# Scans and gates of a recurrence in turns, and thirteen modulation tiles folded on VectorE

**Trace summary.** One profiled execution on the slowest core, in us unless ns is written; L12 is line 12 of the kernel. 1 busy time (PEld: TensorE's weight loads), 2 busy tenths in 40 slices (PEclk: granted clock), 3 DMA queues, 4 the chain that ended last, 5 costly groups with the idle time before them and its releaser, 6 DMA issues.

```text
span 3240.0 us, 37547 instructions
## 1 busy us (share of the span) xinstructions
PE 3171.5 (98%) x14084; PEld 2513.9 (78%) x14084; DVE 2060.2 (64%) x3455; ACT 1248.9 (39%) x2295; POOL 425.9 (13%) x186
## 2 busy tenths in 40 slices
PE   8999999999999999999999999999999999999999
PEld 7877778878778656767778888888888888888887
DVE  7678354367898899546646896777761455555554
ACT  4365222233223322235433335999982211111111
POOL 0000000014132000000002444333334000000000
PEclk9999999999999999999999999999999999999999
DMA  5243324332242454221122444676867555555553
GB/s 211 59 126 124 102 71 146 121 109 95 72 155 84 143 172 134 72 79 52 59 91 95 133 139 137 176 206 193 219 177 231 205 187 190 188 189 190 187 190 115
DMA packets 285845, 455.77 MB, mean 141 GB/s; under 512 B 148952, under 2 KB 156248, under 8 KB 285280
## 3 DMA queue, kind: packets, MB, share of 16 engines
q1 hardware_dynamic: 150560, 409.84, 37.9%
q10 hardware_dynamic: 135104, 43.52, 6.0%
HBM read 372.01 MB, written 81.26 MB: 140 GB/s over the span
## 4 chain that ended last, share of the span: by engine, by line
PE 91%; DVE 6%; ACT 1%; issue 1%; DMA 0%; POOL 0%; ACTq 0%; DVEq 0%
PE psum L644 91%; DVE wl L1489 1%; ACT wh L1077 1%; DVE yb L1701 0%; DVE psum L1865 0%; DVE trig L1584 0%; DVE lb L1692 0%; DVE st L1942 0%; DVE cs L1699 0%; DVE y L1703 0%; DVE trig L1587 0%; DVE trig L1586 0%; DVE trig L1589 0%; DVE trigw L1588 0%; DVE trigw L1585 0%
## 5 line engine op out<-in xcount | busy, mean ns | idle before, releaser
L644 PE MATMUL psum<-h_hi,wh 128*128 128x512 f32 x2144 | 857.0, 400 | 32.7 <-DVE h_lo L1633 13.2
L1489 DVE TENSOR_TENSOR wl<-ring,wh 128x1024 fp32r<-128x1024 f32 (+2 forms) x322 | 375.7, 1171 | 747.4 <-ACT wh L1077 746.4
L644 PE MATMUL psum<-h_lo,wh 128*128 128x512 f32 x2144 | 849.2, 396 | 0.0
L644 PE MATMUL psum<-h_hi,wl 128*128 128x512 f32 x2144 | 849.2, 396 | 0.0
L1077 ACT ACTIVATE wh<-ring 128x1024 fp32r<-128x1024 f32 (+2 forms) x492 | 504.6, 1027 | 813.5 <-PE psum L644 789.3
L2235 POOL TENSOR_TENSOR wl<-ring,wh 128x1024 fp32r<-128x1024 f32 x170 | 423.0, 2489 | 1784.3 <-ACT wh L1077 1784.3
L644 PEld LDWEIGHTS psum<-h_hi,wh 128*128 128x128 f32 x2144 | 406.4, 190 | 133.1 <-issue 40.6
L644 PEld LDWEIGHTS psum<-h_hi,wl 128*128 128x128 f32 x2144 | 405.8, 189 | 95.8
L644 PEld LDWEIGHTS psum<-h_lo,wh 128*128 128x128 f32 x2144 | 406.3, 190 | 88.5 <-issue 1.7
L644 PE MATMUL psum<-ews_hi,wh 128*128 128x512 f32 x1024 | 404.1, 395 | 0.7 <-ACT ga L1456 0.7
L644 PE MATMUL psum<-ews_hi,wl 128*128 128x512 f32 x1024 | 404.0, 395 | 0.0
(11 more groups left out here) (384 smaller groups left out, 3776.6 us busy)
## 6 DMA issues: line engine op xcount, KB each, us to landing
ring<-tables SPq DMA_DIRECT2D x256, 512.0 KB, 3.6
acts_scratch<-ga SPq DMA_DIRECT2D x128, 256.0 KB, 2.2
gates_scratch<-stage ACTq DMA_DIRECT2D x8, 4096.0 KB, 26.2
abuf<-acts_scratch SPq DMA_DIRECT2D x128, 256.0 KB, 3.8
gbuf<-gates_scratch SPq DMA_DIRECT2D x128, 256.0 KB, 4.0
ring<-w_up SPq DMA_DIRECT2D x44, 512.0 KB, 3.6
ring<-w_modb SPq DMA_DIRECT2D x32, 512.0 KB, 3.6
ring<-w_moda SPq DMA_DIRECT2D x16, 512.0 KB, 5.6
```

The lines of the kernel that those rows point to most:

```text
L644: return nc.tensor.matmul(out, lhsT, rhs, start=first, stop=last, **kw)
L1489: TT(wl, slot(t, 0, size[t]), wh.bitcast(F32), ALU.subtract).then_inc(S("low_by_ve"), 1)
```

**Old kernel.**

| | before |
|---|---|
| median of 3 runs | 3241.24 us (3238.25 to 3242.54) |
| the profiled execution | 3241.85 us, span 3240.0 us |
| PE busy | 3171.5 us (98%) |
| DVE busy | 2060.2 us (64%) |
| ACT busy | 1248.9 us (39%) |
| chain that ended last | PE 91%, DVE 6%, ACT 1%, issue 1% |

**Task.**

```python
m_x = (jax.nn.silu(c) @ w_mod + b_mod).reshape(B, 6, 1, 1024)      # 48 columns of 128
xr = dwconv1d(h @ w_in[:, :1280])                                  # context 256 and x 512 tokens
for direction in (0, 1):                                           # forward, backward
    r = sigmoid(xh @ wa + ba); i = sigmoid(xh @ wx + bx)           # gates, blocks of 256 channels
    log_a = -8.0 * r * softplus(-lam)
    a, bt = exp(log_a), sqrt(-expm1(2.0 * log_a)) * (i * xr)
    h_t = a_t * h_{t-1} + bt_t                                     # scan: context, then x
p = h @ w_in; y_r = gelu(rg) * (y_f + y_b)
y_g = gelu(u) * (w_s @ rmsnorm(gelu(v)) + b_s)
merged = sigmoid(gr) * (y_r @ w_pr) + sigmoid(gg) * (y_g @ w_pg)
x = x + m_x[2] * (merged @ w_out)
h2 = rmsnorm(x) * (1 + m_x[4]) + m_x[3]                            # then the convolutional FFN, m_x[5]
```

**Patch.** VectorE gates units 0 to 4, and then scans unit n and gates unit n+5 in turns. Fourteen modulation tiles stay between the gates. Thirteen others move behind u0 to u6 and pg0 to pg5: VectorE multiplies the tile by silu(c), adds its eight chunks into one, and TensorE sums the partitions with one matmul of 16 columns against ones. Where they are mixed in, the split of weights looks five tiles ahead instead of three. Two semaphores of a later stage become one. ScalarE's code for the gates, decays and roots is as before.

```diff
-MA, MB = 64, 64
-MODB_LATE = 27
-MODB = [MODB_LATE * n // (2 * NR) for n in range(2 * NR + 1)]
+MA, MB, MS = 64, 64, 16
+MODB_FOLD, MODB_LATE = 14, 27
+MODB = [MODB_FOLD * n // (2 * NR) for n in range(2 * NR + 1)]
+FOLDED = {f"u{n}": MODB_FOLD + n for n in range(7)} | {f"pg{n}": MODB_FOLD + 7 + n for n in range(6)}
...
+            def folded_modulation(name):
+                if name in FOLDED:
+                    k = FOLDED[name]
+                    pe.wait_ge(S("mod_folded"), k - MODB_FOLD + 1)
+                    mm(mods[:, k - MODB_FOLD, :], wchunk(TILE[f"modb{k}"], 0), ones[:, 0:MS], True, True)\
+                        .then_inc(PE, 1)
+            pe.wait_ge(S("v_read"), NB)
             for u in range(HG):
                 project(f"u{u}", h)
+                folded_modulation(f"u{u}")
...
-            for g in range(4):
-                for j in range(5):
-                    n = 5 * g + j
... (gates of unit n, the five operations that are now unit(n, j))
-                for j in range(5):
-                    n = 5 * g + j
... (scans of unit n, now scans(n, j))
+            for n in range(5):
+                unit(n, n)
+            for n in range(2 * NR):
+                scans(n, n % 5)
+                if n + 5 < 2 * NR:
+                    unit(n + 5, n % 5)
+                if n == 2 * NR - 7:
+                    low_after(TILE["rg0"] - RH)
+                if n == 2 * NR - 6:
                     low_after(TILE["rg0"] - 1)
+                if n in (2 * NR - 4, 2 * NR - 2):
+                    low_after(TILE[f"rg{(n - 2 * NR + 4) // 2}"])
...
+            def fold_modulation(name):
+                if name in FOLDED:
+                    t = TILE[f"modb{FOLDED[name]}"]
+                    tile_here(ve, t)
+                    w = slot(t, 0, D).rearrange("p (c w) -> p c w", w=P)
+                    link(TT(w, w, silu_c.unsqueeze(2).to_broadcast([P, KD, P]), ALU.mult))
+                    for half in (4 * P, 2 * P):
+                        link(TT(slot(t, 0, half), slot(t, 0, half), slot(t, half, half), ALU.add))
+                    TT(wchunk(t, 0), wchunk(t, 0), wchunk(t, 1), ALU.add).then_inc(S("mod_folded"), 1)
...
             for n in range(NB + 1):
-                low_after(TILE[f"u{n}"])
+                fold_modulation(f"u{n + 1}")
+                low_after(TILE[f"u{n}"], R)
+                low_of_modulation(f"u{n}")
...
                 low_after(TILE[f"pr{n}"])
+                fold_modulation(f"pg{n}")
                 low_after(TILE[f"pr{n}"] + 1)
...
+            tile_used(ve, TILE[f"modb{MODB_LATE - 1}"])
+            link(TT(mod[:, 16 + MODB_FOLD:late, 0:1], mods[:, 0:MODB_LATE - MODB_FOLD, 0:1],
+                    bm[:, 16 + MODB_FOLD:late, 0:1], ALU.add))
+            link(STT(a2, mod[:, 32:40, 0], 1.0, V("g2"), ALU.add, ALU.mult))
```

More of the change, by code:

```diff
@@ L97 @@
     stage(f"u{_u}", ["BT"], True, lambda k, u=_u: ("u_gelu", u + 1))
+    if f"u{_u}" in FOLDED:
+        stage(f"modb{FOLDED[f'u{_u}']}", ["T"], False)
 stage("mix", ["B"] * (HG - 1) + ["BT"], False, lambda k: ("yg_mixed", k + 1))
@@ L105 @@
     stage(f"pg{_u}", ["BT"], True, lambda k, u=_u: ("pg_mul", u + 1))
+    if f"pg{_u}" in FOLDED:
+        stage(f"modb{FOLDED[f'pg{_u}']}", ["T"], False)
 for _u in range(KD):
@@ L353, in build @@
         modb = psum[:, 4:8, :].rearrange("p b (n r) -> p (b n) r", r=MB)
+        mods = psum[:, 6, :].rearrange("p (n r) -> p n r", r=MS)
         bw, bt = ar("bw", B + 25600, 2, 2 * P, F32R), ar("bt", B + 26112, 2, 2 * P, F32R)
@@ L500, in _, with fetch_modulation @@
             stream("v", "w_v", 8)
-            stream("u", "w_u", HG)
+            def fetch_modulation(name):
+                if name in FOLDED:
+                    k = FOLDED[name]
+                    fetch(TILE[f"modb{k}"], io["w_modb"][k])
+            for u in range(HG):
+                fetch(TILE[f"u{u}"], io["w_u"][u])
+                fetch_modulation(f"u{u}")
             fetch(TILE["mix"], io["w_sT"])
@@ L513, in _ @@
                 fetch(TILE[f"pg{n}"], io["w_pg"][n])
+                fetch_modulation(f"pg{n}")
                 if n == 1:
@@ L855, in _ @@
                 project(f"pg{n}", ygs, ready="yg_ready" if n == 0 else None)
+                folded_modulation(f"pg{n}")
             summed("out", 1, KD, (5,), 1, act=mgs, ready="mg_split")
@@ L1077, in high, with high_after @@
                 A(whl(e, 0, size[t])[0], slot(t, 0, size[t]), ACT.Copy).then_inc(S("high_ready"), 1)
-            def high_after(t):
-                while next_high[0] < len(WHOLE_OF) and WHOLE_OF[next_high[0]] <= t + RH:
+            def high_after(t, ahead=RH):
+                while next_high[0] < len(WHOLE_OF) and WHOLE_OF[next_high[0]] <= t + ahead:
+                    if ahead > RH and WHOLE_OF[next_high[0] - RH] > t:
+                        break
                     high(next_high[0])
@@ L1161, in _, with high_of_modulation @@
                 high_after(TILE[f"rg{n}"])
+            def high_of_modulation(name):
+                if name in FOLDED:
+                    high_after(TILE[f"modb{FOLDED[name]}"], R)
             for half in range(2):
                 for kg in range(4):
-                    high_after(TILE[f"v{4 * half + kg}"])
+                    high_after(TILE[f"v{4 * half + kg}"], R)
                 tile_used(act, TILE[f"v{4 * half + 3}"])
@@ L1176, in _ @@
                 A(ug[:, n, :], bank(b), ACT.Gelu_apprx_tanh).then_inc(S("u_gelu"), 1)
-                high_after(TILE[f"u{n}"])
+                high_after(TILE[f"u{n}"], R)
+                high_of_modulation(f"u{n}")
                 if n < NB:
@@ L1201, in _ @@
                     A(mt[:, 2 * (n % 2) + j, :], bank(b), ACT.Tanh, scale=0.5).then_inc(S(f"{name}_tanh"), 1)
-                    high_after(TILE[f"{name}{n}"])
+                    high_after(TILE[f"{name}{n}"], (RH, R)[j])
                     input_map(2 * n + j)
-                    high_after(TILE[f"map{2 * n + j}"])
+                    high_after(TILE[f"map{2 * n + j}"], (RH, R)[j])
                     last = f"pr{n}" if j == 0 else f"pg{n}"
@@ L1209, in _ @@
                     else:
-                        high_after(TILE[last])
+                        high_after(TILE[last], R)
+                        high_of_modulation(last)
             def squares(k, src, first, ready):
@@ L1375, in _ @@
             high_after(TILE["f"])
-            act.wait_ge(S("f_abs"), 1)
+            act.wait_ge(S("f_dve"), 1)
             A(fl[1], fl[2], ACT.Exp, scale=-1.0).then_inc(S("f_act"), 1)
-            act.wait_ge(S("f_one"), 1)
+            act.wait_ge(S("f_dve"), 2)
             A(fl[4], fl[3], ACT.Ln).then_inc(S("f_act"), 1)
@@ L1489, in low, with low_after @@
                 TT(wl, slot(t, 0, size[t]), wh.bitcast(F32), ALU.subtract).then_inc(S("low_by_ve"), 1)
-            def low_after(t):
-                while next_low[0] < HALF[TILE["ui0"]] and WHOLE_OF[next_low[0]] <= t + RH:
+            def low_after(t, ahead=RH):
+                while next_low[0] < HALF[TILE["ui0"]] and WHOLE_OF[next_low[0]] <= t + ahead:
+                    if ahead > RH and WHOLE_OF[next_low[0] - RH] > t:
+                        break
                     if LOW[next_low[0]][0] == "low_by_ve":
@@ L1671, in _ @@
             ve.wait_ge(S("xr_ready"), NR)
-            for g in range(4):
-                for j in range(5):
-                    n = 5 * g + j
[L1675 to L1686, removed]
-                    low_after(TILE["rg0"] - 1)
-                for j in range(5):
-                    n = 5 * g + j
[L1690 to L1705, removed]
@@ new lines, in unit @@
+            def unit(n, j):
+                c = n % NR
+                ve.wait_ge(S("decay"), 2 * n + 2)
+                link(STT(lq, la[:, j, :], 1.0, lw[:, j, :], ALU.add, ALU.mult))
+                TS(la[:, j, :], lq, -1.0, 1.0, ALU.mult, ALU.add).then_inc(S("a_ready"), 1)
+                ve.wait_ge(S("gate_tanh"), 4 * n + 4)
+                STT(lb[:, j, :], ri[:, n % 2, :], 1.0, xr[:, c, :], ALU.add, ALU.mult).then_inc(S("lru_in"), 1)
+                ve.wait_ge(S("a_ready"), n + 1)
+                ve.wait_ge(S("lru_in"), n + 1)
+                link(STT(lb[:, j, :], la[:, j, :], 1.0, lb[:, j, :], ALU.add, ALU.mult))
@@ new lines, in scans @@
+            def scans(n, j):
+                c = n % NR
+                ve.wait_ge(S("root"), n + 1)
+                link(STT(lb[:, j, :], lb[:, j, :], 0.5, lw[:, j, :], ALU.mult, ALU.mult))
+                aj, bj = la[:, j, :], lb[:, j, :]
+                if n < NR:
+                    link(v.tensor_tensor_scan(cs, aj[:, T:TX], bj[:, T:TX], 0.0, ALU.mult, ALU.add))
+                    v.tensor_tensor_scan(y[:, c, :], aj[:, 0:T], bj[:, 0:T], cs[:, TC - 1:TC], ALU.mult,
+                                         ALU.add).then_inc(S("lru_done"), 1)
+                else:
+                    link(v.tensor_tensor_scan(cs[:, ::-1], aj[:, T:TX][:, ::-1], bj[:, T:TX][:, ::-1], 0.0,
```

(40 more changed lines are left out.)

**After the run.** Slower: a run takes 0.55% more time than it did.

The changed kernel takes 3258.89 us (median of 4 runs, 3258.48 to 3262.32), against 3241.89 us for the kernel before beside it: 17.0 us more, a ratio of 1.0055 (95% interval 1.0044 to 1.0067). The profiled execution has a span of 3257.0 us against 3240.0.

A forecast was written before the change was run, and what follows sets the result against it. Where the change acts, TensorE and VectorE share the limit. VectorE's turns, last scans, lows and stalls give 157.7 us, ending near 329; TensorE inherits some 12.5, new matmuls add 3: 15.5 us slower, 3256.5 us, range 3246 to 3265.

The forecast's parts named there:

- The main cause: VectorE in the recurrence: gating unit n+5 right after scanning unit n, it stands still for ScalarE's decay; stalls 34.0 us.
- The size of a stall: VectorE waiting for ScalarE's tanh and exp: twelve of 1.97 us; at group starts 3.7, 3.7 and 3.0 us.
- VectorE's end: End of VectorE's work in the recurrence: 157.7 us of work and stalls, ending at about 329 instead of 316.4 us.
- the plain work of a turn: VectorE's turns in the recurrence without stalls: ten of 6.4 us and five of 7.1 us.
- The start at 171: VectorE's first scans start at about 171, not 176.2 us, as three modulation tiles fewer precede them.
- What TensorE inherits: TensorE, waiting for the rg weights, takes over some 12.5 us of VectorE's later end.
- the 22.6 us of removed matmuls: TensorE in the recurrence: thirteen modulation tiles of 1.74 us removed; the saved 22.6 us become waiting.
- The new matmuls: TensorE after the recurrence: thirteen 16-column matmuls come back later, about 3 us.
- One sentence was wrong as it stood: Kernel before, groups' middles: VectorE scanned four more units meanwhile and found its input ready; no size given.
- The way to a faster kernel: Recurrence: decays early enough to hide, no VectorE stalls, TensorE keeps most removed tiles; about 3227 us; chance of faster 0.09.

**Why the prediction was right, and what it mis-sized.**

It forecast 3256.5 us, 15.5 us slower; it came to 3258.9 us, 17.0 us slower.

**The main cause**, as forecast, is a stall on VectorE that the new order makes. The decay of unit n+5 overwrites buffers that the scans of unit n (a unit is 128 channels) read, so ScalarE may start it only behind them. With the gates of unit n+5 next in VectorE's order, VectorE waited for ScalarE's tanh and exp in all 15 turns, 34.5 us in all, where the kernel before waited 16.4 us in the same stage. The scans ended at 332.1 instead of 316.4 us. The cause is shown: with the same distance and the same work, but with three or two units scanned and then three or two gated in a turn, the waits were 6.2 us and the kernel took 3225.9 us. With the old order of five and five put back and the folded modulation tiles kept it took 3235.0 us, and with the new order alone, nothing folded, 3262.4 us.

**The size of a stall.** Twelve stalls at 1.97 us and three at 3.7, 3.7 and 3.0 us were forecast, 34.0 us together. The trace has twelve at 2.01, and 3.64, 3.71 and 2.98 us, 34.5 us together. The Trainium skill, ScalarE: Activation LUTs, section "What ACT_TABLE_LOAD costs", gives an activation 186 ns and 0.833 ns per element, 93 ns more for each per-partition pointer operand, and an overlap of 93 ns between two in a row. By that page a 768-wide one with scale and bias from memory is an estimate of 1.01 us at 0.92 us distance; the trace agrees, with durations of 1.01 to 1.03 us and starts 0.94 us apart.

**VectorE's end** was forecast near 329 us, 157.7 us after a first scan at 171. It came 159.9 us after a first scan at 172.2. The term that was mis-sized is the plain work of a turn: ten at 6.4 and five at 7.1 us were forecast, 6.5 and 7.25 were measured (8.5 us from turn to turn with the stall, in the first ten). In the kernel before another instruction follows a long scan at once, 1.20 us from start to start, and takes 0.93 us; in the changed kernel a wait follows, and the two count with 1.28 and 0.96 us. As printed, the forecast's terms (10 x 6.4, 5 x 7.1, 5 x 3.6, 5.8 and 34.0) also add up to 157.3 and not 157.7 us. The start at 171 assumed 5.2 us from three modulation tiles fewer, and the trace has 4.0. The tiles gave what was forecast, as the first scan came 35.5 us after the recurrence's first gate on TensorE and before 40.9 us after it; but that gate itself was 1.3 us later in this execution, behind a stretch of lower clock (0.91 from 60 to 80 us) that two other runs with the same code up to there didn't have.

**What TensorE inherits** was forecast as 12.5 us and was 15.5 us, for these reasons. That the 22.6 us of removed matmuls turn into waiting held: TensorE waited 31.6 us between 140 and 345 us (19.8 for ScalarE to empty the gates' banks, 11.8 for rg's low parts) against 5.3 us before.

**The new matmuls**, thirteen of 16 columns, were put at 3 us on top, and from rg5 on the kernel lost only another 1.5 us. The rows between bear the 3 us out. From the start of u0 to the mix stage, with seven of the matmuls between, the distance to the kernel before grew from 15.7 to 17.9 us (398.1 and 413.9 us, 442.9 and 460.8): a u round took 5.79 us with one and 5.58 us without, and the seventh waited 0.4 us for its fold. The eight gating rounds hold the other six. There the kernel before lost time of its own: after a wait of 3.6 us TensorE ran with a granted clock of 0.78 in the mean from 474 to 478 us, between its levels of 1.2 and 2.4 GHz, and took 0.63 us for a matmul at first instead of 0.39, while at the same place in the changed kernel, after a wait of 3.3 us, the clock was 1.00. That gave the changed kernel some 1.3 us back. From the second round to the out stage, with five of the matmuls between, the distance grew again by 0.7 us (485.6 and 502.0 us, 649.3 and 666.4). So the 1.5 us are partly luck of the two profiled executions, and the luck is about as large as the 1.3 us by which the recurrence began later.

**One sentence was wrong as it stood**: that before, in the groups' middles, VectorE found its input ready. It did so for the first three units of a group; for the fourth and fifth it waited 1.1 to 5.3 us, since ScalarE was itself waiting for TensorE's gates. The sum was not built on it, as it went from absolute times, but the true added wait is 34.5 - 16.4 = 18.1 us and not 34.5.

**The way to a faster kernel** that the prediction named, with the decays early enough to hide and some 3227 us, did not happen in this change; it is what turns of three and two units gave, at 3225.9 us.

**What to carry to other kernels.**

Where two engines hand buffers to each other in a ring, put at least one other piece of work (a scan, or the gates of another unit) between releasing a slot and asking for what the other engine writes into it. Here scans of 2.9 us behind the release hide an answer of 2.0 us, and a finer interleave without them costs 21 us. Turning n by n looks smoother than groups, but the slots must be counted: with five slots, a distance of five in turns of one unit leaves nothing to hide behind. And before moving work off the busiest engine, find what ends its last wait: 22.6 us of matmuls taken from TensorE gave 6.4 us in the old order, since the weights' low parts came from VectorE, and 3.5 us, within the noise, in the stalled one.

**What the runs showed that was not expected.**

TensorE was slower after some of its waits. After 7.96 us of waiting in the changed kernel, the gates of one unit took 8.31 us instead of 5.38; the mean granted clock from 220.1 to 228.3 us was 0.64 of full speed, between the two levels of 1.2 and 2.4 GHz, and from 140 to 345 us it was 0.91, against 0.98 before. Not every wait did that: of two of 1.4 us, the gates behind the first took 5.40 us and those behind the second 7.09. The slow gates at 220 us held nothing up, as ScalarE's decay behind them still waited 0.75 us for VectorE's scan.

A switch between tanh or exp and the root cost only the load: `la` ended at 168.57 us, the load ran from 168.58 for 1.28 us, and the first root started at 169.87. The Trainium skill, ScalarE: Activation LUTs, section "What ACT_TABLE_LOAD costs", states about 1283 ns for the load, which the trace confirms with 1.28 us, and about 1380 ns of drain beside it, 2.66 us for a switch. The trace has 1.30 us from the last activation to the next, so no such drain is in this path, and the measurement decides.

Shortening the distance from five units to four removed 29.9 us of waits for decays and brought 15.9 us of waits for roots, the one ahead of the first scan included: a batch on the far engine (five roots behind one table load) sets where the near engine's order may be cut.
